# Two key and value slots of head 0 multiplied among the modulation's tiles, and ten weight slots used unsplit instead of eight

### What does this kernel compute?

```python
mod = jax.nn.silu(c) @ ada_w + ada_b            # (2048) @ (2048, 6144)
shift, scale, gate = jnp.split(mod, 3, axis=-1)
h = rms_norm(x, norm_w) * (1 + scale[:, None, :]) + shift[:, None, :]
z = h @ w_in                                    # q|k|v of branch A, gates, q, k, v of branch B, merge gates
...
y = x + gate[:, None, :] * (merged @ w_out)
```

### What does the change do?

The list begins with the first key slot and the first value slot of head 0; behind the second key slot stand six own slots. These two first slots are loaded ahead of tiles 49 and 54 of the modulation and multiplied behind them. From the tenth slot on, the list is the same as before. Ten slots instead of eight are used unsplit: the two named, the second and third key slot and six own slots. (Before: two key slots, one value slot and five own slots.) The roles of the split (place of the parts, POOL or DVE) are counted from the first split slot, so they move by two.

```diff
         if h == 0:
-            units.insert(2, units.pop(4))
-        for i, slot in enumerate(mixed(units, fill, [2] * 8 + [1] * 4)):
+            units.insert(1, units.pop(4))
+        for i, slot in enumerate(mixed(units, fill, [2] * 8 + [1] * 4 if h else [0, 0, 6] + [2] * 5 + [1] * 4)):
...
-EARLY, EARLY_MORE = 8, 10
+EARLY, EARLY_MORE = 10, 12
+IN_ADA = {49: 0, 54: 1}
...
                 if m >= ADA_RING:
                     sp.wait_ge(s["ada_used"], m - ADA_RING + 1)
+                if m in IN_ADA:
+                    load(IN_ADA[m])
                 sp.dma_start(wide_raw[:, m % ADA_RING, :], ...)
             for n in LOAD_ORDER:
-                load(n)
+                if n not in IN_ADA.values():
+                    load(n)
...
-            def unit(n, h, u, c, quarter):
+            def unit(n, h, u, c, quarter, blocks=None):
-                if quarter == 0 and c == 0:
+                if (quarter == 0 or blocks) and c == 0:
                     if ui >= 2:
                         pe.wait_ge(s["conv_done"], ui - 1)
                     else:
-                        pe.wait_ge(s["ada_row"], 8)
+                        pe.wait_ge(s["ada_row"], 6)
...
-                blocks = range(4) if WIDTH[n] == 1 else [quarter]
+                blocks = blocks or (range(4) if WIDTH[n] == 1 else [quarter])
...
                 ada(m, c, k)
                 if k == 2 and c:
                     mod_turn(c - 1)
+                if m in IN_ADA:
+                    n = IN_ADA[m]
+                    pe.wait_ge(*arrival(n))
+                    unit(n, *SLOTS[n][1:], WIDTH[n] - 1, blocks=range(WIDTH[n]))
...
             for n, slot in enumerate(SLOTS):
                 kind = slot[0]
-                if kind == "gate":
+                if kind == "gate" or n in IN_ADA.values():
                     continue
```

### Where does the old version spend its time?

The page is one execution under the profiler, slowest core; times in us unless marked ns, Lnnn a source line. Parts: engine busy times, 40 slices in busy tenths (PEclk is TensorE's granted clock), DMA queues, the critical chain, the costliest instruction groups (busy, mean ns, idle before and its releaser), DMA issues.

```text
span 1019.9 us, 17036 instructions; the slowest of 8 cores (997.1 to 1019.9 us)
## 1 busy us (share of the span) xinstructions
PE 922.7 (90%) x6419; PEld 665.0 (65%) x6419; DVE 557.2 (55%) x963; ACT 432.9 (42%) x947; POOL 559.8 (55%) x509
## 2 busy tenths in 40 slices
PE   1687789899999999999999999999889999999987
PEld 0122136677777777877777786678667887777644
DVE  1013354665656656575665748633773537638744
ACT  1232124535354553544554355633333433446643
POOL 2001235866668676675857667835773347635332
PEclk9979999899999999999999999999999999999999
DMA  9999965654656464565545456845877577549997
GB/s 226 295 329 291 334 192 158 165 170 122 184 166 174 133 180 144 148 190 158 173 143 155 141 170 180 239 132 167 219 208 211 190 218 221 140 139 271 292 279 237
DMA packets 146821, 200.98 MB, mean 197 GB/s; under 512 B 11293, under 2 KB 82198, under 8 KB 146100
## 3 DMA queue, kind: packets, MB, share of 16 engines
q1 hardware_dynamic: 138240, 184.59, 61.2%
q10 hardware_dynamic: 8052, 14.66, 4.9%
q0 software_dynamic: 448, 0.65, 0.7%
HBM read 197.20 MB, written 2.66 MB: 196 GB/s over the span
## 4 chain that ended last, share of the span: by engine, by line
PE 60%; DMA 17%; DVE 10%; POOL 6%; issue 4%; ACT 3%; SPq 0%; ACTq 0%; DVEq 0%; POOLq 0%
PE ps L1901 26%; PE ps L1929 15%; DMA wide_raw<-in_ada_w 10%; PE ps L1648 4%; DMA late_raw<-in_w_out 3%; POOL wlo L615 3%; PE ps L1590 3%; PE ps L1894 2%; DVE wlo L615 2%; PE ps L1719 1%; PE ps L1706 1%; PE ps L1924 1%; PE ps L1921 1%; DMA qB<-in_w_out 1%; DVE H L615 1%
## 5 line engine op out<-in xcount | busy, mean ns | idle before, releaser
L1901 PE MATMUL ps<-whi,H 128*128 128x512 f32 x872 | 320.2, 417 | 16.3 <-POOL wlo L615 9.6
L615 POOL TENSOR_TENSOR wlo<-raw,whi 128x512 fp32r<-128x512 f32 x144 | 206.1, 1441 | 118.9 <-ACT whi L608 118.6
L1901 PEld LDWEIGHTS ps<-whi,H 128*128 128x128 f32 x872 | 165.2, 189 | 66.2 <-POOL wlo L615 17.0
L608 ACT ACTIVATE whi<-raw 128x512 fp32r<-128x512 f32 x231 | 142.0, 631 | 121.4 <-PE ps L1901 69.2
L1901 PE MATMUL ps<-wlo,H 128*128 128x512 f32 x436 | 172.0, 394 | 0.0
L1929 PE MATMUL ps<-H,whi 128*128 128x512 f32 x344 | 114.2, 413 | 0.0
L615 DVE TENSOR_TENSOR wlo<-raw,whi 128x512 fp32r<-128x512 f32 x87 | 78.9, 908 | 55.8 <-ACT whi L608 55.4
L1894 PE MATMUL ps<-wide_raw,cz 128*32 128x512 f32 x256 | 68.9, 669 | 40.8 <-DMA wide_raw<-in_ada_w 38.3
L1901 PEld LDWEIGHTS ps<-wlo,H 128*128 128x128 f32 x436 | 83.0, 190 | 16.2 <-issue 4.1
L1557 POOL TENSOR_TENSOR H<-xT,H 128x512 fp32r<-128x512 f32 x12 | 17.7, 1487 | 122.8 <-ACT H L912 122.8
L615 POOL TENSOR_TENSOR Ol<-raw,Oh 128x512 fp32r<-128x512 f32 x46 | 66.6, 1453 | 29.8 <-ACT Oh L608 29.8
(11 more groups left out here) (342 smaller groups left out, 1837.2 us busy)
## 6 DMA issues: line engine op xcount, KB each, us to landing
raw<-in_w_in SPq DMA_DIRECT2D x286, 256.0 KB, 4.4
wide_raw<-in_ada_w SPq DMA_DIRECT2D x64, 512.0 KB, 12.2
late_raw<-in_w_out SPq DMA_DIRECT2D x40, 256.0 KB, 8.9
gB<-in_w_in SPq DMA_DIRECT2D x34, 256.0 KB, 3.6
qB<-in_w_in SPq DMA_DIRECT2D x32, 256.0 KB, 3.1
vB<-in_w_in SPq DMA_DIRECT2D x32, 256.0 KB, 4.9
gB<-in_ada_w SPq DMA_DIRECT2D x30, 256.0 KB, 3.1
raw<-in_ada_w SPq DMA_DIRECT2D x22, 256.0 KB, 4.9
```

Source lines behind the costliest of these rows:

```text
L608: act.activation(for_split(part(n, 0), n), for_split(landing(n), n), ACT.Copy).then_inc(s["hi"], 1)
L615: eng.tensor_tensor(for_split(part(n, 1), n), for_split(landing(n), n), for_split(part(n, 0), n).bitcast(F32), ALU.subtract).then_inc(s[se ...
L1901: ins = mm(out, x, part(n, low), start=first and m == 0, stop=final and m == 2)
```

### What were the times without the change?

| | before |
|---|---|
| time, median of 3 runs | 1017.97 us (1015.0 to 1017.97) |
| profiled execution, its own time | 1021.65 us |
| its span (core 6, the slowest; all cores 997.1 to 1019.9) | 1019.9 us |
| PE busy | 922.7 us, 90% |
| DVE, ACT, POOL busy | 557.2, 432.9, 559.8 us |
| chain that ended last, by engine | PE 60%, DMA 17%, DVE 10%, POOL 6% |
| DMA of `ada_w` on that chain | 10% of the span |
| bytes moved by DMA | 200.98 MB |

### Faster or slower?

Slower: a run takes 3.0% more time than it did.

| | before | after |
|---|---|---|
| time, median of 4 runs each | 1017.46 us | 1048.96 us (1045.01 to 1060.96) |
| ratio | | 1.0302, 95% interval 1.0266 to 1.0337 |
| profiled execution, its span | 1019.9 us (core 6) | 1046.9 us (core 5) |
| PE busy | 922.7 us | 935.4 us |
| mean granted clock of the cores | 0.984 to 0.991 | 0.964 to 0.978 |

The kernel is 3.0% slower, 31.5 us by the medians.

A forecast was written before the change was run, and what follows sets the result against it. The prediction took DMA as the bound up to about 137 us and PE from 140.41 us on; -6.9 + 0.9 + 1.6 + 0.5 + 0.5 = -3.4 us gave 1014.5 us, range 1010.5 to 1018.5.

The forecast's parts named there:

- the last one of the sum: Behind the stretch after the modulation: what follows is bound by PE in the same order and should simply shift.
- Modulation bound by the DMA, TensorE the chain behind it: Up to about 137 us DMA bounds the kernel at 326 GB/s; from 140.41 us PE is the chain without a gap.
- Two unit slots of 3.43 us leave the stretch: In the PE-bound stretch behind the modulation: two unsplit unit slots go, 2 x 3.43 = 6.9 us less.
- the slow first slot stays: Behind the modulation: the half-clock dip, 5.11 us instead of 3.43, stays with whichever slot comes first.
- Two more unsplit slots cost 0.9 us: Two more slots unsplit: the unit costs 3.43 instead of 2.74 us, the own slot 0.86 instead of about 0.69.
- 1.6 us of loads: In the modulation: the two loads bring 0.5 MB more through a full DMA, 1.6 us at 326 GB/s.
- 0.5 us of backlog: Among the tiles from 49 on: 6.9 us of products just about fit PE's free 6.5 us; half a microsecond may remain.
- Half a microsecond for low parts that come too late: First split slots wanted earlier, blocks of h finished later, POOL needing 1.44 us per low part: 0.5 us added.
- The way to the other side: Among the tiles: dense products lower the clock to 0.50, the ring of eight tiles starves, end at about 1021.5 us.

### Why was the prediction wrong?

The prediction was 1014.5 us, 3.4 us faster; the kernel took 1048.96 us against 1017.46 us, 3.0% slower.

**The step that failed** was the last one of the sum: that all work behind the tenth weight slot is bound by TensorE in the same order and simply shifts, at a cost of nothing. The order does stay on TensorE. On VectorE it does not. Who makes the low part of a split weight slot, GpSimd three times and VectorE the fourth, is counted over the split slots; with ten slots unsplit instead of eight the count moves by two. As a head has 32 split slots, the moved turn hits the same places of one head after another. It puts a low part of up to 1.8 us right ahead of five of the eight state updates of a head, where only one had one before, and TensorE waits for these updates. The five heads from the third on take 319.6 instead of 301.4 us as a mean of the cores.

**That this is the main cause is shown both ways.** With the turns alone put back, the changed kernel took 1017.68 us, on a chip on which the kernel before took 1022.61 us (ratio 0.9966, 0.9946 to 0.9985). With the turns alone moved, the kernel before became 3.6% slower (1059.43 us, ratio 1.036, 1.0302 to 1.0418). In that kernel the five heads take 319.6 us again. The places of the split parts, which move by two as well, cost nothing that shows: they are moved in the first of these kernels too.

**How it costs.** In one head of the changed kernel TensorE waits 2.16 and 1.36 us for the state, within nine microseconds in which it is busy 5.70; over the next nine its granted clock is 0.62. On the slowest core a head takes 64.7 instead of 60.3 us; over five heads idle time gives 12.1 us of the 22.0 and slower products 9.9. With only the two low parts ahead of the fifth and sixth state updates made behind them, the clock in these heads was 1.00 again, a head took 61.75 us and the kernel 1037.42 us (ratio 1.0157), nearly half of the loss regained. The rest belongs to the moved turns too, since putting them back removes all of it, but which waits make it up was not taken apart.

Three things in the Trainium skill bear on this. "PSUM — Partial Sum Buffer", section "Engine vs sequencer instructions", says that the queues of ScalarE, VectorE and GpSimd are strictly first in, first out; the traces agree, the short state update (0.33 us) starts only as the low part ahead of it ends (378.56 against 378.64 us). "SBUF — State Buffer", section "Who interferes with whom", says that a VectorE instruction with two inputs in SBUF and a GpSimd instruction that reads SBUF contend, and that the later of the two is blocked until the first ends. The traces agree: the low part that VectorE starts at 376.89 us, while GpSimd is making one (376.38 to 378.10 us), takes 1.75 us, and ends 0.54 us behind GpSimd's; one that stands alone takes 0.68 us. "TensorE: Matmul & The Clock Gate", section "HAM oscillation — how this bites in real kernels", tells of a kernel whose waits for its data lower the clock anew in each turn of its loop; here too the fall comes back, five times in the five heads on core 5 and three to five times on the others, and it goes when the waits are shortened.

**Step by step.**

The absolute times of single cores differ by up to 9 us within one execution, so the terms are read here from means of eight cores, good to about a microsecond: three profiled kernels with the two slots among the tiles (the changed kernel, the same with the turns put back, and with two low parts held back) against three without. The mark is a fixed step of TensorE behind the tenth slot; the first key turn is the transpose of the scaled keys of head 0, some 24 us behind it.

- Modulation bound by the DMA, TensorE the chain behind it: right. TensorE became full among the tiles (4.00 of 4.00 us), and the chain went back to the DMA before their end.
- Two unit slots of 3.43 us leave the stretch, 6.9 us, and the slow first slot stays: right in kind, too much by nearly 2 us. With the turns put back, the way from the last tile to the mark took 18.2 us with the slots among the tiles and 23.2 us without, 5.0 us. The slow first slot did not simply stay: it was there on six of eight cores with the slots among the tiles and on three without.
- Two more unsplit slots cost 0.9 us: right. On cores where the clock stayed at 1.00, the way from the first slot behind the modulation to the mark took 18.9 us before and 19.75 us with ten unsplit slots and none moved.
- 1.6 us of loads and 0.5 us of backlog: about right. The last tile ended at 134.7, 135.7 and 136.2 us with the slots among the tiles, and at 133.6, 133.9 and 134.0 us without, 1.7 us later in the mean. Which of the two it was is not shown.
- Half a microsecond for low parts that come too late: too high, if anything. From the mark to the first key turn the kernels with the move took 24.3 us and those without 24.2 us.
- The way to the other side, that dense products among the tiles bring the clock to 0.50 there: it did not happen more than without them. From 100 us to the last tile, a core was at 0.50 for 3.1 us in the mean, with the slots and without. The clock did fall in the heads, after waits.

Up to the first key turn the change brought 3.1 us, against the 3.4 us of the sum. Taken without the turns, the whole change measures -0.34% (-0.15 to -0.54%), about -3.5 us. So the sum was good for the stretch that it was about; that it came so near owes something to errors of up to 2 us that cancel, and the interval of the measurement is wider than the difference.

The information was at hand before the run. The description of the change says itself that the turns of GpSimd and VectorE move by two; the function that deals out the low parts counts from the first split slot, and four divides the number of split slots of a head. The sum put this at nothing. What was missing was to ask of each list in the program whether its period and its start still meet the steps of the head as they did.

### What carries over to other kernels?

When a change adds or drops elements of a list that is dealt out in turns, compare the assignment of every later element, not only the order of the engine that the change is about; where the period of the turns divides the period of the loop, a shift by one is repeated in each round. Keep the phase of such turns as a number of its own, so that it can be set back: here one starting value was worth 3%. On a short chain between two engines, put no long instruction ahead of the short one that the other engine waits for, and price a wait of TensorE with the clock that follows it.

### What did the runs show of the hardware?

- Single waits of 2.16 and 1.36 us, seven microseconds apart, with TensorE busy 5.70 of 9.00 us, were enough for the granted clock to fall: 0.62 over the next nine microseconds, at full load. With waits of 0.48 and 0.95 us near the same places it stayed at 1.00 in all five heads of that core. Just under half of what the five heads lost came as slower products (9.9 us of 22.0).
- Dense products with 128 columns among products with 32 columns did not lower the clock: a core spent 3.1 us at 0.50 from 100 us to the last tile, with them and without. They filled time in which TensorE had waited for the DMA; with their 0.5 MB of loads the last tile ended 1.7 us later.
- The kernel before ends its modulation from 128.7 to 137.5 us on the eight cores of one execution, and which core is late changes: core 2 ended at 136.2 us there and at 128.8 us in the kernel before with its turns moved. A lead of a few microseconds is read from the mean of the cores, not from the slowest ones.
- The same low part on VectorE took 0.68 us or up to 1.8 us. All 59 that took over 0.75 us in the changed kernel began while GpSimd was at work, and so did 17 of the 93 shorter ones. An instruction that is short on the profile page's average can be the long one where it matters.
